# Storing every weight by partitions in DRAM, in a streamed transformer block on eight cores

## The chip, the cores and the metric

The kernel runs on one Trainium2 chip, on all 8 of its cores at once. Each core has its own copy of the inputs in DRAM and computes 64 of the 512 tokens; nothing is sent between cores. The metric is the device time in microseconds of the slowest core; the median of 3 runs is compared.

## The reference

One block of a network with batch 1, 512 tokens and width 2048, all in float32:

```python
mod = silu(c) @ w_mod + b_mod                      # 2048 -> 6 x 2048
h = rms_norm(x, pre_mix_norm) * (1 + sc1) + sh1
proj = h @ w_in                                    # 2048 -> 9728
y_a = sliding_window_sink_attention(q_a, k_a, v_a, sinks) @ w_branch_a
y_b = hgrn2_output(hgrn2_chunkwise(q_b, f_b, i_b, lb), g_b) @ w_branch_b
merged = sigmoid(gate_a) * y_a + sigmoid(gate_b) * y_b
x = x + g1 * rms_norm(merged @ w_out, post_mix_norm)
h = rms_norm(x, pre_ffn_norm) * (1 + sc2) + sh2
a, b = split(h @ w_ffn_up)                         # 2048 -> 2 x 5504
y = (gelu(causal_conv3(a)) * b) @ w_ffn_down       # 5504 -> 2048
x = x + g2 * rms_norm(y, post_ffn_norm)
```

## The kernel before

**One stream of weights.** Every core reads all the weights. They are cut into pieces of 2 MB, 128 partitions by 4096 float32 values (16 KB in each partition); the pieces of `w_in_half` are 1 MB, with 8 KB in each partition. The pieces pass through a ring of five slots in the on-chip memory, `weight_ring`. The order of the stream is written out in `stream_order`: pieces of `w_mod` (48 of them) mixed with `w_in` (32) and `w_in_half` (12), then `w_a` (4), `w_b` (4), `w_out` (8), one last piece of `w_mod`, then `w_up` (43) and `w_down` (21 and a half). The first 8 pieces of `w_in` (numbers 0 to 7) come in the head of the stream, 8 more beside the `w_in_half` pieces, and the 16 gate pieces together, just ahead of `w_a`.

**Who issues and who waits.** `load(n)` in the program of SP (SyncE) issues piece n. It waits until the piece that was in the slot before has been used: `mod_steps` for a piece of `w_mod`, which VectorE multiplies into `mod_acc` (line 770), and `piece_done` for all others, which TensorE uses as matmul operands (lines 474 to 512, 419, 586, 692, 669). Then line 373 issues one transfer for the piece, and the users wait on `landed[slot]`. All piece transfers are on one queue and are served by the core's 16 DMA engines.

**How a weight lies in DRAM.** `IN_SHAPES` gives the shapes. All weights but one are stored as (pieces, 128, 4096): a piece is 2 MB in one run, and the rows of two neighbouring partitions are 16 KB apart. `w_down` alone is stored as (128, 688 x 128): the row of one partition holds its part of all pieces, so a piece is 128 runs of 16 KB that begin 344 KB apart. The input `x_t` is also stored by partitions, 32 KB each, and is loaded in four quarters of 8 KB per partition.

Of the kernel before, what the change touches and what calls it, by code (L numbers as in the profile page):

```python
# [29 lines left out]
P = 128  # L30
# [5 lines left out]
L = OWN + HALO  # L36
# [10 lines left out]
FB = DFF // P  # L47
# [3 lines left out]
NLEV = 2 + len(LEVELS)  # L51

PIECE = 4096
SLOTS = 5
WIDE = PIECE // KT
UNITS = PIECE // P
QUAD = 4
# [19 lines left out]
MODS = len(MOD_PIECES)  # L77
# [3 lines left out]
IN_FIRST, IN_Q, IN_I, IN_F, IN_QB, IN_G, IN_GA, IN_GB, IN_END = 0, 4, 8, 12, 20, 24, 28, 36, 44  # L81

IN_HALVES = IN_QB - IN_I
UP_GROUPS = -(-FB // QUAD)
DOWN_UNITS = KT * FB
# [102 lines left out]
def block_kernel(nc, x_t, x_loc, vecs, tabs, sinks, att_bias, lev_mask, w_mod, w_in, w_in_half, w_a, w_b, w_out, w_up,  # L188
                 w_down, out):
    with ExitStack() as ctx:  # L190
# [67 lines left out]
        mod = sb("mod", [P, 6 * KT])  # L258
# [97 lines left out]
        @block.sync  # L356
        def _(sp):
            def load(n):

                kind, k = STREAM[n]  # L360
                if BEFORE[n] is not None:
                    old = STREAM[BEFORE[n]]
                    if old[0] == "mod":
                        sp.wait_ge(mod_steps, MOD_STEPS * (old[1] + 1))
                    else:
                        sp.wait_ge(piece_done, PE_NO[old] + 1)
                if kind == "down":
                    src = w_down[:, k * PIECE:min((k + 1) * PIECE, DOWN_UNITS * P)]
                elif kind == "in":
                    src = w_in[k] if k < IN_I else w_in_half[k - IN_I] if k < IN_QB else w_in[k - IN_HALVES]  # L370
                else:
                    src = dict(mod=w_mod, a=w_a, b=w_b, out=w_out, up=w_up)[kind][k]
                sp.dma_start(ring[:, SLOT[n], 0:src.shape[1]], src).then_inc(landed[SLOT[n]], 16)

            sp.dma_start(vec[:], vecs).then_inc(vec_landed, 16)
            load(0)
            for q in range(4):
                k = slice(q * QUARTER * T, (q + 1) * QUARTER * T)
                sp.dma_start(flat(h_t)[:, k], x_t[:, k]).then_inc(x_landed[q], 16)
            for n in range(1, len(STREAM)):  # L380
                if STREAM[n] == ("in", IN_Q):
                    sp.dma_start(tab[:], tabs).then_inc(tab_landed, 16)
                    sp.dma_start(sink[:], sinks).then_inc(sink_landed, 16)
                    sp.dma_start(flat(prob), att_bias).then_inc(bias_landed, 16)
                    sp.dma_start(flat(masks[:]), lev_mask).then_inc(mask_landed, 16)
                if STREAM[n] == ("a", 0):

                    sp.wait_ge(misc_done, M_STATE[HH - 1] + 1)
                    sp.dma_start(flat(x2), x_loc).then_inc(own_landed, 16)
                load(n)  # L390
            for half in range(2):
                sp.wait_ge(out_ready, half + 1)
                sp.dma_start(out[:, half * KT // 2 * OWN:(half + 1) * KT // 2 * OWN],
                             flat(y2[:, half * KT // 2:(half + 1) * KT // 2, :])).then_inc(out_stored, 16)
            sp.wait_ge(out_stored, 32)
# [919 lines left out]

IN_SHAPES = dict(
    x_t=(P, KT * T), x_loc=(P, KT * L), vecs=(P, VECS), tabs=(P, TABS), sinks=(L, AH), att_bias=(L, AH * KEYS),
    lev_mask=(L, NLEV * L), w_mod=(MODS, P, PIECE), w_in=(IN_END - IN_HALVES, P, PIECE),
    w_in_half=(IN_HALVES, P, PIECE // 2), w_a=(4, P, PIECE), w_b=(4, P, PIECE),
    w_out=(8, P, PIECE), w_up=(FB, P, PIECE), w_down=(P, DOWN_UNITS * P))  # L1320


def build_program(nc):
# [97 lines left out]
```

## Time and profile before

| | us |
|---|---|
| median of 3 runs | 1101.2 (1099.92 to 1105.43) |
| the profiled execution, its time | 1099.7 |
| its span, on the slowest core | 1097.8 (all cores: 1089.8 to 1097.8) |

The profile is of one execution on its slowest core, core 0. A queue's share is the time that its packets took, as a share of the span of 16 DMA engines. The chain of waits is the chain of work that ended last, followed back from the end, so a DMA in it is a transfer from its issue to its landing. In a table of stretches, DMA share is the mean busy share of the 16 DMA engines and GB/s is what they moved.

### The profile page before, as it was taken

How to read it: one execution, taken by the hardware profiler on the slowest of the kernel's cores; microseconds unless marked ns; L12 is line 12 of the kernel's file. 1: busy time of each engine (PE TensorE's matmuls, PEld its weight loads, DVE VectorE, ACT ScalarE, POOL GpSimd, SP SyncE). 2: the span in 40 equal slices, each digit the busy share in tenths (PEclk: the TensorE clock that was granted, in tenths of full speed). 3: DMA queues.
4: the chain of work that ended last, by engine and by line, in shares of the span. 5: the costliest groups of instructions: out<-in, count | busy, mean ns of one | idle time of the engine just before them, and what ended most of it. 6: DMA issues, size and time to landing. Idle time of an engine off the chain costs nothing.

```text
span 1097.8 us, 25388 instructions; the slowest of 8 cores (1089.8 to 1097.8 us)
## 1 busy us (share of the span) xinstructions
PE 926.1 (84%) x11850; PEld 766.3 (70%) x11850; DVE 392.6 (36%) x755; ACT 150.8 (14%) x304; POOL 0.6 (0%) x8
## 2 busy tenths in 40 slices
PE   3687878899999999989799999888687776877886
PEld 1344447799894455688799999887676665766775
DVE  1777844465347778634213100411111111200001
ACT  3100011031002355432101000010000000100000
POOL 0000000000000000000000000000000000000000
PEclk9898988899999999989898999699999999899899
DMA  9999999969999999999999999899999999999994
GB/s 287 330 335 337 338 315 326 340 237 314 341 346 340 324 339 339 337 340 329 327 341 334 338 341 339 287 328 326 334 338 339 338 340 335 331 329 340 339 337 165
DMA packets 26543, 357.34 MB, mean 325 GB/s; under 512 B 3011, under 2 KB 3267, under 8 KB 3717
## 3 DMA queue, kind: packets, MB, share of 16 engines
q1 hardware_dynamic: 26439, 355.73, 96.6%
q8 instruction: 93, 1.52, 0.5%
q14 instruction: 11, 0.09, 0.0%
HBM read 355.19 MB, written 0.52 MB: 324 GB/s over the span
## 4 chain that ended last, share of the span: by engine, by line
DMA 52%; PE 36%; DVE 8%; issue 2%; ACT 1%; SPq 0%; DVEq 0%; ACTq 0%
PE bank L419 18%; DMA weight_ring<-w_mod 17%; DMA weight_ring<-w_up 15%; DMA weight_ring<-w_in 10%; DMA weight_ring<-w_down 10%; DVE mod_acc L770 6%; PE bank L669 6%; PE bank L692 4%; PE bank L512 4%; PE bank L678 1%; ACT region_t L1157 1%; PE bank L488 1%; PE bank L503 1%; PE bank L652 1%; PE bank L443 0%
## 5 line engine op out<-in xcount | busy, mean ns | idle before, releaser
L770 DVE SCALAR_TENSOR_TENSOR mod_acc<-weight_ring,c_silu,mod_acc 128x512 f32<-128x512 f32 x352 | 237.4, 744 | 94.2 <-DMA weight_ring<-w_mod 94.1
L419 PE MATMUL bank<-region_x,weight_ring 128*64 128x68 f32 (+1 forms) x3456 | 221.5, 247 | 25.8 <-DMA weight_ring<-w_in 23.9
L419 PEld LDWEIGHTS bank<-region_x,weight_ring 128*64 128x64 f32 (+1 forms) x3456 | 214.5, 160 | 32.9 <-issue 18.7
L692 PE MATMUL bank<-region_v,weight_ring 128*64 128x68 f32 x2752 | 102.9, 235 | 56.2 <-DMA weight_ring<-w_up 45.7
L692 PEld LDWEIGHTS bank<-region_v,weight_ring 128*64 128x64 f32 x2752 | 97.1, 147 | 63.9 <-DMA weight_ring<-w_up 52.4
L669 PE MATMUL bank<-weight_ring,region_x 128*64 128x128 f32 x1376 | 92.9, 291 | 30.7 <-DMA weight_ring<-w_down 30.7
L586 PE MATMUL bank<-region_x,weight_ring 128*128 128x512 f32 x256 | 111.3, 594 | 0.0
L669 PEld LDWEIGHTS bank<-weight_ring,region_x 128*64 128x64 f32 x1376 | 83.3, 146 | 36.3 <-DMA weight_ring<-w_down 34.9
L669 PE MATMUL bank<-weight_ring,region_v 128*64 128x128 f32 x1376 | 89.2, 283 | 2.1 <-issue 2.1
L586 PEld LDWEIGHTS bank<-region_x,weight_ring 128*128 128x128 f32 x256 | 48.1, 190 | 58.5 <-issue 58.4
L669 PEld LDWEIGHTS bank<-weight_ring,region_v 128*64 128x64 f32 x1376 | 78.3, 142 | 5.6 <-issue 2.6
L1058 DVE TENSOR_TENSOR region_f<-bank,tab 128x264 f32<-128x264 f32 (+1 forms) x11 | 4.7, 426 | 164.9 <-PE bank L692 164.9
L1284 ACT COPY region_f<-bank 128x128 f32<-128x128 f32 x59 | 15.7, 266 | 342.1 <-PE bank L669 342.1
L512 PE MATMUL bank<-weight_ring,region_x 128*128 128x128 f32 x512 | 59.0, 276 | 0.6 <-issue 0.6
L512 PEld LDWEIGHTS bank<-weight_ring,region_x 128*128 128x128 f32 x512 | 57.7, 192 | 1.7 <-issue 1.6
L488 PE MATMUL bank<-weight_ring,region_x 128*128 128x512 f32 x128 | 57.1, 599 | 0.0
L1097 DVE TENSOR_SCALAR region_v<-bank,post 128x64 f32<-128x64 f32 x16 | 4.5, 284 | 125.8 <-ACT region_v L1311 125.8
L488 PEld LDWEIGHTS bank<-weight_ring,region_x 128*128 128x128 f32 x128 | 23.7, 190 | 29.9 <-issue 29.9
L443 PEld LDWEIGHTS bank<-ones,mod_acc 128*64 128x64 f32 x512 | 18.6, 154 | 20.3 <-DVE mod_acc L770 16.7
L474 PE MATMUL bank<-region_x,weight_ring 128*128 128x192 f32 x64 | 18.7, 459 | 15.9 <-DVE region_x L805 15.9
L443 PE MATMUL bank<-ones,mod_acc 128*64 128x1 f32 x512 | 19.7, 207 | 13.2 <-DVE mod_acc L770 13.2
L457 PE MATMUL bank<-region_f,ones 128*128 128x512 f32 x32 | 15.4, 644 | 16.6 <-ACT region_f L1127 16.6
(157 smaller groups left out, 614.2 us busy)
## 6 DMA issues: line engine op xcount, KB each, us to landing
weight_ring<-w_mod SPq DMA_DIRECT2D x48, 2048.0 KB, 19.0
weight_ring<-w_up SPq DMA_DIRECT2D x43, 2048.0 KB, 26.1
weight_ring<-w_in SPq DMA_DIRECT2D x32, 2048.0 KB, 22.3
weight_ring<-w_down SPq DMA_DIRECT2D x21, 2048.0 KB, 26.6
weight_ring<-w_out SPq DMA_DIRECT2D x8, 2048.0 KB, 17.0
weight_ring<-w_in_half SPq DMA_DIRECT2D x12, 1024.0 KB, 14.6
weight_ring<-w_a SPq DMA_DIRECT2D x4, 2048.0 KB, 23.9
weight_ring<-w_b SPq DMA_DIRECT2D x4, 2048.0 KB, 21.3
```

Of the source, the lines that this page charges most:

```text
L419: i = mm(b[r:r + cols, at * WIN:at * WIN + wide], w[:, kt, n * P + r:n * P + r + cols], src(kt)[:, 0:wide], start=kt == 0, stop=kt == kts - 1)
L443: i = mm(sums[r:r + P // 2, tile:tile + 1], mod_acc[:, n % 2, c + r:c + r + P // 2], ones[:, 0:1], start=c < width, stop=c + width >= MOD_W)
L457: i = mm(b[:], ones[:], sq_in[:, n % 3, half * T:(half + 1) * T], start=n == half == 0, stop=2 * n + half == KT - 1)
L474: m = mm(bk[:, n * KEYS:(n + 1) * KEYS], wk[:, i, n * P:(n + 1) * P], h_t[:, kt, 0:KEYS], start=kt == n == 0, stop=kt == KT - 1, skip_grou ...
L488: m = mm(proj_bank(T_FIRST + t)[:], h_t[:, kt, t * P:(t + 1) * P], wi[:, i, :], start=kt == 0, stop=kt == KT - 1)
L503: m = mm(b[0:L, e * KEYS:(e + 1) * KEYS], q_att[r, i, :], k_att[r, i // 4, :], start=True, stop=True)
L512: i = mm(b[:, t * P:(t + 1) * P], h_t[:, kt, t * P:(t + 1) * P], w[:, kt, :], start=kt == 0, stop=kt == KT - 1)
L586: i = mm(b[:], w[:, kt, :], h_t[:, kt, :], start=kt == 0, stop=kt == KT - 1)
L669: return mm(tile_bank(n)[r:r + OWN, 0:P], x, w, start=kt < 2, stop=kt >= kts - 2)
L692: i = mm(group_bank(j)[r:r + P // 2, at * WIN:at * WIN + NARROW], w[:, kt, r:r + P // 2], window(h2_row, kt)[:, 0:NARROW], start=kt == 0, ...
L770: STT(dst, src, c_silu[:, kt:kt + 1], dst, ALU.mult, ALU.add).then_inc(mod_steps, 1)
L1284: act.copy(part_sum[:, n % 2, :], b).then_inc(summed, 1)
```

## The change

All weights but `w_down` are stored transposed in their first two axes: from (pieces, 128, 4096) to (128, pieces x 4096). A piece is then a slice of columns, 128 runs of 16 KB (8 KB in `w_in_half`), one run for each partition. The step between the runs of one piece is the length of a partition's row: 768 KB in `w_mod`, 512 KB in `w_in`, 96 KB in `w_in_half`, 64 KB in `w_a` and `w_b`, 128 KB in `w_out`, 688 KB in `w_up`. The rearrangement is done by the host before the launch. The order of the stream, the slots, the waits, the size of the pieces and all arithmetic stay.

```diff
                 if kind == "down":
                     src = w_down[:, k * PIECE:min((k + 1) * PIECE, DOWN_UNITS * P)]
-                elif kind == "in":
-                    src = w_in[k] if k < IN_I else w_in_half[k - IN_I] if k < IN_QB else w_in[k - IN_HALVES]
+                elif kind == "in" and IN_I <= k < IN_QB:
+                    src = w_in_half[:, (k - IN_I) * PIECE // 2:(k - IN_I + 1) * PIECE // 2]
                 else:
-                    src = dict(mod=w_mod, a=w_a, b=w_b, out=w_out, up=w_up)[kind][k]
+                    at = (k - IN_HALVES if kind == "in" and k >= IN_QB else k) * PIECE
+                    src = {"mod": w_mod, "in": w_in, "a": w_a, "b": w_b, "out": w_out, "up": w_up}[kind][:, at:at + PIECE]
                 sp.dma_start(ring[:, SLOT[n], 0:src.shape[1]], src).then_inc(landed[SLOT[n]], 16)
...
-    lev_mask=(L, NLEV * L), w_mod=(MODS, P, PIECE), w_in=(IN_END - IN_HALVES, P, PIECE),
-    w_in_half=(IN_HALVES, P, PIECE // 2), w_a=(4, P, PIECE), w_b=(4, P, PIECE),
-    w_out=(8, P, PIECE), w_up=(FB, P, PIECE), w_down=(P, DOWN_UNITS * P))
+    lev_mask=(L, NLEV * L), w_mod=(P, MODS * PIECE), w_in=(P, (IN_END - IN_HALVES) * PIECE),
+    w_in_half=(P, IN_HALVES * PIECE // 2), w_a=(P, 4 * PIECE), w_b=(P, 4 * PIECE),
+    w_out=(P, 8 * PIECE), w_up=(P, FB * PIECE), w_down=(P, DOWN_UNITS * P))
...
+    by_partition = lambda w: lay(w.transpose(1, 0, 2).reshape(P, -1))
```

## Rows read from the trace of the kernel before

**Rows 1.** The page: its first line, and the DMA queue of all loads.

```profile
span 1097.8 us, 25388 instructions; the slowest of 8 cores (1089.8 to 1097.8 us)
...
q1 hardware_dynamic: 26439, 355.73, 96.6%
```

**Rows 2.** The page: shares of the chain that ended last.

```profile
DMA 52%; PE 36%; DVE 8%; issue 2%; ACT 1%; SPq 0%; DVEq 0%; ACTq 0%
PE bank L419 18%; DMA weight_ring<-w_mod 17%; DMA weight_ring<-w_up 15%; DMA weight_ring<-w_in 10%; DMA weight_ring<-w_down 10%; DVE mod_acc L770 6%; PE bank L669 6%; PE bank L692 4%; PE bank L512 4%; PE bank L678 1%; ACT region_t L1157 1%; PE bank L488 1%; PE bank L503 1%; PE bank L652 1%; PE bank L443 0%
```

**Rows 3.** The chain in order of time: start us, us, what.

```profile
175.12 22.47 DMA weight_ring<-w_in
...
329.26 17.71 DMA weight_ring<-w_mod
...
508.85 27.64 DMA weight_ring<-w_in
...
757.73 23.31 DMA weight_ring<-w_up
...
957.39 27.45 DMA weight_ring<-w_down
```

**Rows 4.** The page: transfers by tensor, count, KB each, median us from issue to landing.

```profile
weight_ring<-w_mod SPq DMA_DIRECT2D x48, 2048.0 KB, 19.0
weight_ring<-w_up SPq DMA_DIRECT2D x43, 2048.0 KB, 26.1
weight_ring<-w_in SPq DMA_DIRECT2D x32, 2048.0 KB, 22.3
weight_ring<-w_down SPq DMA_DIRECT2D x21, 2048.0 KB, 26.6
weight_ring<-w_out SPq DMA_DIRECT2D x8, 2048.0 KB, 17.0
weight_ring<-w_in_half SPq DMA_DIRECT2D x12, 1024.0 KB, 14.6
weight_ring<-w_a SPq DMA_DIRECT2D x4, 2048.0 KB, 23.9
weight_ring<-w_b SPq DMA_DIRECT2D x4, 2048.0 KB, 21.3
```

**Rows 5.** Line 373 alone: issue time on SP, ns min/median/max.

```profile
L373 SPq DMA_DIRECT2D weight_ring<-w_up x43: 327/328/328, 664.7 to 926.6; - x43
...
L373 SPq DMA_DIRECT2D weight_ring<-w_down x22: 327/328/328, 932.2 to 1065.2; - x22
```

**Rows 6.** DMA packets of core 0 in 760:950, then in 965:1065.

```profile
DMA packets 4378, 63.78 MB, mean 336 GB/s; under 512 B 484, under 2 KB 484, under 8 KB 484
...
DMA packets 2318, 33.74 MB, mean 337 GB/s; under 512 B 259, under 2 KB 259, under 8 KB 259
```

**Rows 7.** Stretches of core 0: busy us by engine, PEclk, DMA share, GB/s.

```profile
8.00:30.00 22.00, 13.44 (x28) 6.05 (x29) 4.86 (x8) 9.62 (x9) 0.00 (x0) 1.00 1.00 328
...
60.00:140.00 80.00, 69.02 (x337) 37.95 (x337) 59.66 (x104) 4.45 (x6) 0.00 (x0) 0.91 1.00 337
...
450.00:535.00 85.00, 71.48 (x1114) 69.05 (x1112) 38.55 (x71) 30.49 (x40) 0.00 (x0) 0.96 1.00 333
...
600.00:690.00 90.00, 85.76 (x1338) 82.35 (x1338) 12.32 (x23) 3.17 (x7) 0.00 (x0) 0.99 1.00 340
760.00:950.00 190.00, 141.13 (x2942) 129.69 (x2941) 28.64 (x112) 10.50 (x38) 0.00 (x0) 0.95 1.00 336
965.00:1065.00 100.00, 77.41 (x1066) 70.28 (x1066) 3.13 (x11) 4.98 (x23) 0.00 (x0) 0.91 1.00 337
```

**Rows 8.** The same columns for core 2.

```profile
760.00:950.00 190.00, 146.48 (x3048) 136.12 (x3047) 28.95 (x114) 10.75 (x39) 0.00 (x0) 0.94 1.00 336
965.00:1075.00 110.00, 84.24 (x1206) 75.54 (x1206) 3.70 (x13) 5.58 (x26) 0.00 (x0) 0.95 0.99 340
```

**Rows 9.** Transfers issued in 450:535.

```profile
weight_ring<-w_in SPq DMA_DIRECT2D x12, 2048.0 KB, 24.9
```

More of the change, by code:

```diff
@@ L1398 @@
         ffn_conv_w)], axis=1))
+    by_partition = lambda w: lay(w.transpose(1, 0, 2).reshape(P, -1))
     shared = dict(
         vecs=vecs, sinks=lay(np.broadcast_to(arr(attn_sinks)[0][head_order()], (L, AH))), lev_mask=level_masks(),
-        w_mod=mods, w_in=w_in_p, w_in_half=pieces(half, P),
-        w_a=pieces(by_head(arr(w_branch_a)[0]), QUAD * P), w_b=pieces(arr(w_branch_b)[0], QUAD * P),
-        w_out=pieces(arr(w_out)[0], WIDE), w_up=pieces(up, WIDE), w_down=lay(down))
+        w_mod=by_partition(mods), w_in=by_partition(w_in_p), w_in_half=by_partition(pieces(half, P)),
+        w_a=by_partition(pieces(by_head(arr(w_branch_a)[0]), QUAD * P)),
+        w_b=by_partition(pieces(arr(w_branch_b)[0], QUAD * P)),
+        w_out=by_partition(pieces(arr(w_out)[0], WIDE)), w_up=by_partition(pieces(up, WIDE)), w_down=lay(down))
     padded = np.concatenate([np.zeros((T, D), np.float32), arr(x)[0]])
```

## The prediction

> **What bounds the kernel now.** I read the page first: the profiled execution has a span of 1097.8 us on core 0, and the queue with all loads holds the 16 DMA engines for 96.6% of it [rows 1]. A kernel like that moves with the rate of its transfers, and a change of where weights lie in DRAM can touch nothing else. Second, the chain of waits: 52% of it is DMA, 36% TensorE, 8% VectorE, and the DMA part is w_mod, w_up, w_in and w_down with 17, 15, 10 and 10% [rows 2]. Third, the same chain in order of time, to see which stretches a transfer sets. The reader is to see where DMA steps stop and begin again: the chain has w_mod and w_in landings until 175.12 + 22.47 = 197.6 us, is mostly TensorE's until 329.26, is DMA's again until 508.85 + 27.64 = 536.5, is TensorE's until 757.73, then DMA's to the end, with w_down from 957.39 [rows 3]. Stretches that a transfer sets and that this change touches are therefore about 198 + 207 + 200 = 605 us. In the 220 us between 537 and 757 TensorE is in front: in 600:690 it is busy 85.8 of 90 us at a clock of 0.99 [rows 7], and w_out lands 17.0 us after its issue where w_up takes 26.1 [rows 4], so pieces lie ready there and a small change of rate is taken up by the ring.
>
> Fourth, the stretches by rate, because w_down is already stored in the new way and w_up in the old. In 760:950, all w_up, core 0 moves 336 GB/s; in 965:1065, all w_down, 337, both at a DMA share of 1.00 [rows 7]. That pair is the nearest thing to a measurement of the change inside the profile of before.
>
> **The change part by part.** No instruction is added or removed. The moved bytes are 139 pieces of 2.097 MB and 12 of 1.049 MB [rows 4]: 304 MB, or 905 us of DMA at 336 GB/s.
>
> Issue on SP: a strided piece could cost SP more. It doesn't: the median issue is 328 ns for w_up and 328 ns for w_down [rows 5]. Cost 0. SP has no work but this and its waits for slots.
>
> Packets: a piece in one 2 MB run could go in larger packets than 128 runs, so that the change would add packets. The two stretches say no: 63.78 MB in 4378 packets is 14.6 KB for each with w_up, 33.74 MB in 2318 is 14.6 KB with w_down, small semaphore packets included [rows 6]. Both go by 16 KB rows of one partition already. Cost 0, and no gain.
>
> The rate of a 16 KB row that has its neighbour far away instead of adjacent: on core 0 it is 337 against 336, +0.3%. On core 2 it is 340 against 336, +1.2% [rows 8]. But contiguous pieces reach 340 too, on core 0 in 600:690 [rows 7], and 333 in 450:535, so a per cent of difference between stages is there with one layout. I take the rate as unchanged for w_mod, w_up, w_in_half, w_a, w_b and w_out, with 0 to 1.2% of gain as the one bound: 605 us x 0.003 = 1.8 us by core 0, x 0.012 = 7.3 us by core 2. I take 0 because core 0 is the slowest core and shows almost none.
>
> The step between rows is not that of w_down in all tensors. w_down's 344 KB is an odd multiple of 8 KB and w_up's 688 KB an odd multiple of 16 KB, but w_in gets exactly 512 KB, a power of two, and so do w_out, w_a and w_b with less. DMA engines that work through equal rows in step would then ask at the same time for addresses that differ in high bits only, which could fall on the same part of the memory. The trace has no row with such a step at 16 KB rows. The nearest is the load of x_t in 8:30, 8 KB rows at a step of 32 KB, mixed with w_mod: 328 GB/s against 337 in 60:140, 2.7% less [rows 7]; its smaller rows and the start are reasons as good as the step. From below the cost is 0 (w_down). How much of w_in lies where it counts: 8 pieces in the head up to 198 us, 12 issued in 450:535 [rows 9], and I allow 3 of the 8 between: 23 pieces, 48.2 MB, 144 us at 336 GB/s; the rest, w_a, w_b and w_out lie where TensorE is in front. By x_t's row that costs 144 x 0.027 = 3.9 us. I take 0 as the likeliest, as the row nearest in size of rows and in step is w_down's, and keep 3.9 us and more for the range.
>
> Here a rule of the Trainium skill speaks against the change: "DMA: Bandwidth & Descriptors", section "Latency and other measured facts", reports for copies of 128 rows of 16 KB between DRAM tensors 214 GB/s at full rate, 207 at a row pitch of 512 KB, 164 at 2 MB and 103 at 4 MB. No run here shows that yet. By its 207 against 214, an estimate, w_in would lose 3.4%, 144 x 0.034 = 4.9 us, and the time would be 1106; by the trace's rows alone it stays 1101.
>
> Sum: 0 (issue) + 0 (packets) + 0 (rate). The profiled execution took 1099.7 us, 1.9 over its span, and 1.5 below the median of 1101.2 that the runs show. The forecast is 1099.7 + 0 = 1099.7 by the profile's own time and 1101 on the scale of the medians. A difference under 0.5%, 5.5 us, is about what a measurement of this kernel can't tell from none: 1095.7 to 1106.7 counts as the same.
>
> **The rivals.** *The power of two costs more* (slower). Place: w_in, above all the 16 gate pieces ahead of 536 us, where TensorE already waits for them, and the w_in pieces of the head. It decides from 5.5 us on, so when w_in runs 3.8% or more below 336 GB/s, at 323 or less. At 300 GB/s it costs 144 x 0.12 = 17 us, 1118. For it: no row here proves such a step harmless. The Trainium skill's rule above is this rival in its mild form, and its 164 GB/s at 2 MB shows that it can grow. Against it: w_in has 128 rows of the very size that w_down reads without loss, and the ring queues several pieces, so engines drift apart. Chance 0.3, all other losses included.
>
> *The new layout is a bit better* (faster). If core 2's 340 against 336 is the layout and not the stage, 605 us x 0.012 = 7.3 us come off: 1094. For it: the fastest w_down stretch is above its w_up stretch on both cores shown. Against it: core 0 shows 0.3%, and w_b and w_out reach 340 in the old layout. Beyond that, TensorE takes over in more places, so it gives no more than this. Chance 0.2.
>
> *The change doesn't reach the engines at all*: if rows of 16 KB are what each packet moves in either case, the memory may see no difference, and the time is 1101. This is the mechanism of the forecast itself. What speaks for it are the equal packets [rows 6]; nothing in the trace speaks against it. With small gains and losses that stay inside 5.5 us its chance is 0.5.
>
> **How the numbers follow.** Faster 0.2, same 0.5, slower 0.3. The range reaches down past the faster rival's 1094 by the 3 us that stage rates scatter, to 1091, and up to the 1118 at which w_in runs at 300 GB/s; I leave 0.07 below and 0.13 above it. The likeliest case's own range is 1096 to 1106.
>
> **What the profile after would show.** Packets, 26439 on the loads' queue, and the 328 ns issues stay; if packets rise, the second step was wrong. 760:950 stays within 334 to 340 GB/s; a rise to 340 or more on most cores is the faster rival. The stretch with w_in alone, 450:535 before, keeps 333 GB/s and landings of about 25 us; if it falls below 323, landings grow to 27 us and more, the first w_mod piece of each later stage comes late, and TensorE's wait for w_in grows, the power of two is what costs. If w_mod (768 KB) or w_up (688 KB) slow down as well, it is the distance between rows and not the power of two, against what w_down shows; a loss of 3% in all would give 605 x 0.03 = 18 us, and the prediction would be wrong in its main step.

## The result and the profile after

The changed kernel takes 1105.04 us (median of 20 runs) against 1101.95 for the kernel before (20 runs): a ratio of 1.003, with a 95% interval of 1.0019 to 1.0041. By the ratio that is 3.3 us more: small, but its interval leaves out 1. It lies within the 0.5% that the prediction called the same, yet the forecast of no shift is wrong. The profiled execution took 1104.25 us, with a span of 1102.4 on core 2. Ratios here leave out the executions in which the cores of one half of the chip ran longer at a lower clock.

The profile after, first the page, for the loads' queue, the chain and the transfers (us from issue to landing last):

```profile
span 1102.4 us, 25388 instructions; the slowest of 8 cores (1093.1 to 1102.4 us)
...
q1 hardware_dynamic: 26439, 355.73, 96.4%
...
DMA 57%; PE 31%; DVE 8%; issue 2%; ACT 1%; SPq 0%; DVEq 0%
...
weight_ring<-w_mod SPq DMA_DIRECT2D x48, 2048.0 KB, 19.2
weight_ring<-w_up SPq DMA_DIRECT2D x43, 2048.0 KB, 26.0
weight_ring<-w_in SPq DMA_DIRECT2D x32, 2048.0 KB, 24.0
weight_ring<-w_down SPq DMA_DIRECT2D x21, 2048.0 KB, 26.5
weight_ring<-w_out SPq DMA_DIRECT2D x8, 2048.0 KB, 21.4
```

The same 26439 packets [rows 1] carry the same bytes. Core 2 is the slowest now and core 0 was before, so the two pages are of different cores, and two readings that suggest themselves are of the core and not of the change. The chain is 57% DMA here and was 52% on core 0 [rows 2], but core 2 had 49% before and core 0 has 48% now; as the mean of the eight cores it goes from 51.6 to 53.4%. And w_out's 17.0 us [rows 4] were core 0's alone: the other seven cores had 20.5 to 22.1 before, and all have 18.2 to 21.5 now. What holds on all cores is w_in: the mean of the cores' medians goes from 22.5 to 23.3 us.

The line that issues the pieces, on SP of core 2 (ns min/median/max, then first and last start in us):

```profile
L374 SPq DMA_DIRECT2D weight_ring<-w_up x43: 327/328/328, 672.0 to 930.6; - x43
...
L374 SPq DMA_DIRECT2D weight_ring<-w_down x22: 327/328/328, 936.8 to 1068.5; - x22
```

This view dates the loss. The issue costs 328 ns as before. The first w_up piece is issued at 672.0 us instead of 664.7, the last piece of w_down at 1068.5 instead of 1065.2 [rows 5]. These again are two different cores. As means of the eight cores the first w_up piece goes from 663.8 to 668.6 us, the first w_down piece from 930.4 to 932.4 and the last from 1061.0 to 1063.6: 4.8 us are lost ahead of w_up, 2.8 come back over w_up, and 0.6 are lost again over w_down. Stretches of core 0, then of core 2, after (columns as before):

```profile
60.00:140.00 80.00, 70.65 (x333) 39.46 (x332) 60.20 (x105) 4.07 (x5) 0.00 (x0) 0.88 0.99 334
450.00:535.00 85.00, 74.85 (x1122) 71.17 (x1120) 36.47 (x68) 28.56 (x39) 0.00 (x0) 0.96 0.98 326
600.00:690.00 90.00, 85.76 (x1347) 82.27 (x1343) 12.32 (x22) 3.18 (x7) 0.00 (x0) 1.00 1.00 337
760.00:950.00 190.00, 144.33 (x3000) 132.88 (x3001) 28.64 (x112) 10.77 (x39) 0.00 (x0) 0.95 1.00 339
965.00:1065.00 100.00, 76.13 (x1054) 68.67 (x1052) 3.34 (x12) 5.11 (x24) 0.00 (x0) 0.93 1.00 339
```

```profile
450.00:535.00 85.00, 74.32 (x1032) 68.39 (x1030) 41.65 (x76) 28.16 (x37) 0.00 (x0) 0.94 0.99 327
...
760.00:950.00 190.00, 140.81 (x3006) 128.77 (x3005) 28.25 (x111) 10.54 (x39) 0.00 (x0) 0.97 0.99 339
```

In 450:535, the stretch of w_in, core 0 falls from 333 to 326 GB/s; in 760:950, all w_up, it rises from 336 to 339 [rows 7], and core 2 from 336 to 339 as well [rows 8]. As the mean of the eight cores, 450:590 falls from 336.4 (335 to 338) to 326.0 (325 to 327), 3.1%, and 760:950 rises from 336.6 (336 to 337) to 338.4 (338 to 339), 0.5%. Neither pair of ranges overlaps. Where a transfer is waited for, the chain of core 2 shows it, first before, then after:

```profile
510.94 24.61 DMA weight_ring<-w_in
535.69 14.74 PE bank L419 x192
```

```profile
487.06 26.25 DMA weight_ring<-w_in
...
521.36 25.25 DMA weight_ring<-w_in
546.75 14.09 PE bank L420 x192
560.85 26.19 DMA weight_ring<-w_a
587.18 6.18 PE bank L420 x96
```

Before, the transfers gave this core's chain over to TensorE at 535.6 us, and core 0's at 536.5 [rows 3]. Now w_in is waited for until 546.6, and after it w_a once more, until 587.0: with a slower w_in, the stretch that a transfer sets can reach further into what had been TensorE's. It doesn't on every core: w_a is in the chain of three cores now, of one before, and of six in the run below in which w_in alone is changed.

### The profile page after: what moved, and what is told of

Same layout as the page of the kernel before. It is cut to its first block, busy times and chain, and to the rows that moved or that the text cites. A ratio compares the mean times of both kernels' runs of the same rounds, so it can differ in the third digit from the quotient of the medians.

```text
span 1102.4 us, 25388 instructions; the slowest of 8 cores (1093.1 to 1102.4 us)
## 1 busy us (share of the span) xinstructions
PE 923.9 (84%) x11850; PEld 763.0 (69%) x11850; DVE 392.7 (36%) x755; ACT 150.7 (14%) x304; POOL 0.6 (0%) x8
## 3 DMA queue, kind: packets, MB, share of 16 engines
q1 hardware_dynamic: 26439, 355.73, 96.4%
## 4 chain that ended last, share of the span: by engine, by line
DMA 57%; PE 31%; DVE 8%; issue 2%; ACT 1%; SPq 0%; DVEq 0%
DMA weight_ring<-w_mod 18%; PE bank L420 14%; DMA weight_ring<-w_up 14%; DMA weight_ring<-w_down 12%; DMA weight_ring<-w_in 9%; DVE mod_acc L771 6%; PE bank L670 5%; PE bank L513 4%; PE bank L693 3%; DMA weight_ring<-w_a 2%; DMA weight_ring<-w_in_half 2%; PE bank L587 1%; PE bank L653 1%; PE bank L679 1%; ACT region_t L1158 1%
## 5 line engine op out<-in xcount | busy, mean ns | idle before, releaser
L420 PEld LDWEIGHTS bank<-region_x,weight_ring 128*64 128x64 f32 (+1 forms) x3456 | 216.8, 161 | 38.6 <-issue 20.9
L670 PEld LDWEIGHTS bank<-weight_ring,region_x 128*64 128x64 f32 x1376 | 86.1, 150 | 30.9 <-DMA weight_ring<-w_down 29.4
L670 PE MATMUL bank<-weight_ring,region_v 128*64 128x128 f32 x1376 | 86.3, 277 | 2.2 <-issue 2.2
L670 PEld LDWEIGHTS bank<-weight_ring,region_v 128*64 128x64 f32 x1376 | 75.3, 138 | 5.6 <-issue 2.8
```

The source lines that it names most:

```text
L420: i = mm(b[r:r + cols, at * WIN:at * WIN + wide], w[:, kt, n * P + r:n * P + r + cols], src(kt)[:, 0:wide], start=kt == 0, stop=kt == kts - 1)
L670: return mm(tile_bank(n)[r:r + OWN, 0:P], x, w, start=kt < 2, stop=kt >= kts - 2)
```

## Experiments

The variants share one small helper: a table gives, for each weight, how many pieces of room a partition's row has; 0 means that the weight lies by pieces, as in the kernel before. Written with it, the changed kernel is `"mod": 48, "in": 32, "half": 12, "a": 4, "b": 4, "out": 8, "up": 43`. Room beyond the pieces there are is padding that is never read. The arithmetic is the reference's in all but the two stream kernels. Three theories stood against each other: the power-of-two step of w_in (A), the mere distance of the rows (B), and a shift of TensorE's stages against its clock (C).

**Only w_in by partitions.**

```diff
-ROW = {"mod": 48, "in": 32, "half": 12, "a": 4, "b": 4, "out": 8, "up": 43}
+ROW = {"mod": 0, "in": 32, "half": 0, "a": 0, "b": 0, "out": 0, "up": 0}
```

> Only w_in is stored by partitions, with its 512 KB from one partition's row to the next; all other weights lie by pieces as before. Theory A (the power-of-two step slows the reads of w_in): 450:600 drops from about 337 to about 327 GB/s on nearly all cores, the rest stays as before, and the time is 4 to 6 us over before, 1.004 to 1.0055. Theory B (rows far apart are slow to read in whatever tensor): the same drop, as w_in is the tensor, so this run alone does not part A from B. Theory C (the 3 us come from elsewhere, as the stages of TensorE shifted against the clock): 450:600 stays at 334 to 338, time within 0.2% of before.

Measured: 1106.36 us against 1099.16, ratio 1.0073 (1.0044 to 1.0102). 450:590 runs at 325.4 GB/s as the mean of eight cores. This one tensor costs about 8 us (5 to 11), more than the whole change, and more than the 4 to 6 that theory A had priced. So the rest of the change must give something back. In this run the last w_in_half piece is issued at 425.1 us and the first of w_a at 558.5; in the next three runs, on the same chip and without the 512 KB step, at 419.5 to 420.9 and at 549.8 to 550.9 (means of eight cores). So some 5 us go while w_in's first 16 pieces are loaded and some 3 in the 16 gate pieces, as far as single profiles can say in which w_mod lies differently too.

**All but w_in by partitions.**

```diff
-ROW = {"mod": 48, "in": 32, "half": 12, "a": 4, "b": 4, "out": 8, "up": 43}
+ROW = {"mod": 48, "in": 0, "half": 12, "a": 4, "b": 4, "out": 8, "up": 43}
```

> All weights by partitions except w_in, which lies by pieces as before. A: 450:600 is back at 336 to 338 GB/s, w_up keeps the 339 of the changed kernel against 336.5, and the time is 1 to 3 us under before, 0.997 to 0.999. B: w_mod, w_up, w_out are as slow as w_in was, so the time stays 1 us or more over before. C: as the changed kernel, 1.002 to 1.004.

Measured: 1096.10 us, ratio 0.9973 (0.995 to 0.9997). 450:590 is back at 339.6 GB/s. That is the number of theory A. B is out for all tensors but w_in, since rows 688 and 768 KB apart cost nothing, and C is out.

**w_in padded from 512 to 528 KB.**

```diff
-ROW = {"mod": 48, "in": 32, "half": 12, "a": 4, "b": 4, "out": 8, "up": 43}
+ROW = {"mod": 48, "in": 33, "half": 12, "a": 4, "b": 4, "out": 8, "up": 43}
```

> The changed kernel with the rows of w_in padded from 32 to 33 pieces, so that the step is 528 KB instead of 512 KB; no other edit. A: 450:600 goes from 327 to 336 to 340 GB/s and the time to 0.996 to 0.999 of before. B: a row 16 KB further away changes nothing: 327 GB/s, 1.002 to 1.004. C: likewise 1.002 to 1.004.

Measured: 1095.36 us, ratio 0.997 (0.9949 to 0.999), w_in at 339.0 GB/s in 450:590. Rows 16 KB further apart cure the loss: it is the step, not the distance. This version is faster than the kernel before and than the changed one. With all else by partitions, the step of 512 KB thus costs 1.003 - 0.997, or 6.6 us, each ratio being taken against runs of the kernel before made beside it. The stretches 450:590 and 760:950 of core 0, with w_in alone at 512 KB and then with w_in padded:

```profile
450.00:590.00 140.00, 126.56 (x1869) 121.20 (x1867) 52.25 (x99) 33.33 (x45) 0.00 (x0) 0.94 0.99 328
760.00:950.00 190.00, 143.83 (x2976) 132.24 (x2975) 28.67 (x112) 10.51 (x38) 0.00 (x0) 0.95 1.00 339
```

```profile
450.00:590.00 140.00, 128.42 (x1888) 123.00 (x1887) 52.88 (x101) 35.00 (x47) 0.00 (x0) 0.94 1.00 340
760.00:950.00 190.00, 146.18 (x3072) 134.90 (x3070) 28.67 (x112) 11.05 (x40) 0.00 (x0) 0.95 1.00 339
```

The reader is to see that only w_in's stretch differs. Also that w_up reaches 339 in the first of them although it lies by pieces there, on this chip: the rates of stages compare only between runs on one chip.

**All padded.**

```diff
-ROW = {"mod": 48, "in": 32, "half": 12, "a": 4, "b": 4, "out": 8, "up": 43}
+ROW = {"mod": 49, "in": 33, "half": 13, "a": 5, "b": 5, "out": 9, "up": 43}
```

> The changed kernel with one piece of padding in the rows of w_mod (48 to 49), w_in (32 to 33), w_in_half (12 to 13), w_a and w_b (4 to 5) and w_out (8 to 9), so that no step is a multiple of 32 KB but that of half pieces, 104 KB. A, if 768 KB (three times a power of two) costs a little too: w_mod in 60:140 goes from 333 back to 337 or more and the time is 1 to 3 us under the run with w_in padded alone. A, if 768 KB is harmless: the same time as that run. B and C: 1.002 to 1.004.

Measured: 1096.07 us, ratio 0.9977 (0.9963 to 0.9991), the same as with w_in padded alone; 60:140 moves 331.5 GB/s and not 337. The steps of 768, 128, 96 and 64 KB need no cure, to within some 2 us. (The 104 KB of w_in_half are no multiple of 32 KB either.)

**The kernel before again, and w_up alone.**

```diff
-ROW = {"mod": 48, "in": 32, "half": 12, "a": 4, "b": 4, "out": 8, "up": 43}
+ROW = {"mod": 0, "in": 0, "half": 0, "a": 0, "b": 0, "out": 0, "up": 43}
```

> The kernel before once more, for a profile on the same chip as the runs beside it. The stage rates of the padded variants (450:590 at 339 GB/s, 760:950 at 339 to 340) are above those of the first profile of before (336, 336.5) also in tensors that were stored by pieces in the run with w_in alone changed (340 and 337 with w_up by pieces). If the chip or the execution makes that difference, this profile shows 339 in 450:590 and 338.5 in 760:950; if the layout makes it, 336 and 336.5.

> Only w_up is stored by partitions (688 KB step), all else by pieces. If the run with all but w_in changed gained its 3 us through w_up (87 to 90 MB, the largest tensor), this run is at 0.997 to 0.999. If w_up's layout is worth nothing and the gain comes from w_mod, w_out, w_a and w_b, or is no gain at all, it is within 0.1% of before.

Measured on one chip: the kernel before against itself 0.9995 (0.9962 to 1.0027), and its stages at 339.2 GB/s in 450:590 and 340.0 in 760:950, well over the first profile's 336.4 and 336.6. So chips or executions differ by 1% in their rates. w_up alone: 0.9984 (0.9956 to 1.0013), inconclusive. Its rate in 760:950 is 341.1 GB/s against the 340.0, and w_up's stretch, from its first piece to the first of w_down, takes 260.3 us against 262.7 (means of eight cores).

**w_in at a step of 1 MB.**

```diff
-ROW = {"mod": 48, "in": 32, "half": 12, "a": 4, "b": 4, "out": 8, "up": 43}
+ROW = {"mod": 0, "in": 64, "half": 0, "a": 0, "b": 0, "out": 0, "up": 0}
```

> The changed kernel with the rows of w_in padded from 32 to 64 pieces: a step of 1 MB, a power of two once more, where 33 pieces (528 KB) cured it. If the power of two is what costs, a larger one costs as much or more: 450:590 at 327 GB/s or below, time 1.003 or more of before; by the ladder of the Trainium skill (207, 164 and 103 GB/s at 512 KB, 2 MB and 4 MB), an estimate, the loss could double, 315 GB/s and 1.01. If 512 KB itself was special, 1 MB runs at 339 GB/s and 0.997.

The kernel that ran is not quite the one expected: w_in has its step of 1 MB, but all other weights lie by pieces. So it is to be compared with the run with w_in alone at 512 KB. Measured: ratio 1.0373 (1.0302 to 1.0445, from two executions), some 41 us where 512 KB cost 8, far more than the doubling I had allowed. Its profiled execution took 1160.27 us, well over those two, so I compare only stretches within it; core 0:

```profile
450.00:590.00 140.00, 115.89 (x1329) 98.60 (x1328) 63.50 (x111) 41.15 (x55) 0.00 (x0) 0.89 1.00 290
760.00:950.00 190.00, 148.51 (x3152) 137.72 (x3150) 28.65 (x112) 12.66 (x42) 0.00 (x0) 0.96 1.00 340
```

w_in at 290 GB/s beside w_up, by pieces, at 340 in the same execution, with the DMA engines busy all the time in both. Over the eight cores w_in's stretch is at 267 to 294 and w_up's at 339 to 342. Twice the distance is no argument for the loss, as 688 and 768 KB are free; twice the power of two is.

**The disputed cost by itself.** SP streams pieces from one large tensor through the same ring, seen with different steps; no other engine works, and the output is only a copy of part of x.

```python
def rows(step, k):
    width = step * PIECE
    at = k % max(step, 1) * PIECE
    return big[0:P * width].rearrange("(p f) -> p f", p=P)[:, at:at + PIECE]
```

> No part of the block is computed: SP alone streams 32 pieces of 2 MB through the ring of five slots, in 14 phases with all transfers landed between them, on all 8 cores; it leaves out everything else and copies a part of x to the output. Steps from row to row, in order: by pieces, 64, 80, 128, 512, 528, 688, 768, 784, 1024, 1040, 2048, 2064 KB, by pieces. Power-of-two theory: by pieces, 80, 528, 688, 784, 1040 and 2064 KB take the same, about 32 x 2.097 MB / 340 GB/s = 197 us and 2 us of landing; 512 KB about 3% more, 1024 and 2048 KB more than that, 64, 128 and 768 KB at most 1% more. Distance theory: the time grows with the step and padding changes nothing.

Measured, on SP of core 0: start us, us over which the 32 pieces were issued, line. A phase's time is the distance to the next one's start. The phases from L62 on are 128, 512, 528, 688, 768, 784, 1024, 1040, 2048, 2064 KB and by pieces.

```profile
605.25 167.70 SPq L62 DMA_DIRECT2D weight_ring<-big  x32
802.17 186.45 SPq L66 DMA_DIRECT2D weight_ring<-big  x32
1018.93 167.27 SPq L70 DMA_DIRECT2D weight_ring<-big  x32
1215.20 167.09 SPq L74 DMA_DIRECT2D weight_ring<-big  x32
1411.99 168.27 SPq L78 DMA_DIRECT2D weight_ring<-big  x32
1609.46 167.79 SPq L82 DMA_DIRECT2D weight_ring<-big  x32
1805.88 271.31 SPq L86 DMA_DIRECT2D weight_ring<-big  x32
2119.46 166.94 SPq L90 DMA_DIRECT2D weight_ring<-big  x32
2315.68 326.01 SPq L94 DMA_DIRECT2D weight_ring<-big  x32
2694.88 168.44 SPq L98 DMA_DIRECT2D weight_ring<-big  x32
2891.99 169.51 SPq L102 DMA_DIRECT2D weight_ring<-big  x32
3089.81 0.35 SPq L105 DMA_DIRECT2D out_t<-y  x1
```

512 KB takes 1018.93 - 802.17 = 216.8 us where 528 KB takes 196.3; 1024 KB takes 313.6 where 1040 KB takes 196.2; 2048 KB takes 379.2 where 2064 KB takes 197.1. As means of eight cores: 220, 295 and 342 us for the three powers of two (2048 KB takes 377 to 382 us on cores 0 to 3 and 298 to 310 on cores 4 to 7, for which I have no reason), 196 to 199 for 528, 688, 768, 784, 1040 and 2064 KB, 197 for 128. The distance theory is out. But 512 KB costs 12% here and 3% in the block. A hint stands within the phase; core 0, its first and a later stretch (last number GB/s):

```profile
810.00:870.00 60.00, 0.00 (x0) 1.00 1.01 284
960.00:1020.00 60.00, 0.00 (x0) 1.00 0.95 319
```

The stream starts at 284 GB/s just after a pause, when nothing is in flight and all 16 engines begin anew, and ends at 319 with the draining of its last pieces, 327 in 930:990: w_in's rate in the block. It isn't so clear on every core; core 4 still moves 298 GB/s in 960:990.

**Streams without a pause.** The same kernel with other phases. The first eight follow each other without `pause()`; computing is left out as before.

```diff
             for k in range(COUNT):
                 dst, sem = slot()
                 sp.dma_start(dst, rows(32, k)).then_inc(sem, 16)
-            pause()
             for k in range(COUNT):
                 dst, sem = slot()
                 sp.dma_start(dst, rows(33, k)).then_inc(sem, 16)
```

> SP streams pieces again, and nothing of the block is computed. First 8 phases of 32 pieces with no pause between them: by pieces, 688 KB, by pieces, 688, 512, 528, 512, by pieces. Then all transfers land, and 6 phases follow with such a pause after each: 512, by pieces, 688, 512, by pieces, 688. In the first streams the 512 KB phase moved about 285 GB/s just after its pause and 325 at its end. If the loss is that of engines walking equal rows in step, and they drift apart in a queue that never runs empty, the 512 KB phases without a pause run at about 325 GB/s from their start (some 205 us for 32 pieces), as w_in does inside the block, and those after a pause at 300 (220 us). If the step alone sets the rate, all four 512 KB phases take the same. For the far smaller gain: if rows far apart at an odd step are read better than a piece of 2 MB in one run, the 688 KB phases take 1% less than those by pieces (196 against 198 us) in both parts; if that was the place in the first streams, there is no order.

Measured, core 0, from the fourth phase on: 688, 512, 528, 512 KB and by pieces without a pause, then 512 KB, by pieces, 688, 512 KB and by pieces after one each:

```profile
583.62 189.86 SPq L59 DMA_DIRECT2D weight_ring<-big  x32
779.02 199.20 SPq L62 DMA_DIRECT2D weight_ring<-big  x32
984.80 190.13 SPq L65 DMA_DIRECT2D weight_ring<-big  x32
1180.38 203.49 SPq L68 DMA_DIRECT2D weight_ring<-big  x32
1390.19 195.45 SPq L71 DMA_DIRECT2D weight_ring<-big  x32
1614.21 195.06 SPq L75 DMA_DIRECT2D weight_ring<-big  x32
1847.13 173.65 SPq L79 DMA_DIRECT2D weight_ring<-big  x32
2050.80 170.22 SPq L83 DMA_DIRECT2D weight_ring<-big  x32
2250.24 184.08 SPq L87 DMA_DIRECT2D weight_ring<-big  x32
2467.78 170.60 SPq L91 DMA_DIRECT2D weight_ring<-big  x32
```

Without a pause the 512 KB phases take 205.8 and 209.8 us on core 0 (207 each over eight cores), 5% above the 197 of 528 KB; after a pause they take 232.9 and 217.5 (229 and 223). Four of the 32 pieces that land in a phase without a pause are still the previous phase's, so its loss is some 12 us, an estimate, against 30 and 26 over the 688 KB phases after a pause. The pause about doubles the loss, while 688 KB takes 196 us without one and 198 with it. The place in `big` is the same in all four 512 KB phases, so it is no reason. And by pieces, without a pause and between others, a phase takes 199.2 us against 196.7 and 195.7 for the two of 688 KB (means of eight cores); after a pause each, 204.4 and 200.6 against 198.8 and 197.4. The old layout is 1.5% slower, or a little more, than rows far apart at a harmless step.

**w_in padded alone, and the changed kernel again, on one chip.**

```diff
-ROW = {"mod": 48, "in": 32, "half": 12, "a": 4, "b": 4, "out": 8, "up": 43}
+ROW = {"mod": 0, "in": 33, "half": 0, "a": 0, "b": 0, "out": 0, "up": 0}
```

> Only w_in is stored by partitions, with rows padded to 33 pieces (528 KB); all else by pieces. The run with w_in alone at 512 KB took 1.0073 of before. If the power-of-two step is the whole cost, this run is at 0.998 to 1.000 and w_in moves at 338 GB/s or more in 450:590; if rows far apart cost anything in w_in, it stays over 1.002.

> The changed kernel once more, beside the run with w_in alone padded, on one chip: 1.002 to 1.005 of before, and 3 to 6 us over that run, with w_in at 326 to 328 GB/s in 450:590.

Measured: 0.9998 (0.9973 to 1.0024) for w_in padded alone, with 337.5 GB/s in 450:590, and 1.0023 (1.0007 to 1.004) for the changed kernel, with 326.5. The two runs differ by 0.25%, 3 us, the lower end of the 3 to 6 expected. On this one chip w_up in 760:950 moves 336.8 GB/s by pieces (336 to 337) and 338.0 by partitions (338 on every core). Core 0, first w_in padded alone, then the changed kernel:

```profile
450.00:590.00 140.00, 126.62 (x1919) 122.41 (x1917) 50.35 (x97) 34.14 (x47) 0.00 (x0) 0.95 0.99 337
760.00:950.00 190.00, 144.48 (x3040) 132.36 (x3036) 28.50 (x112) 10.78 (x39) 0.00 (x0) 0.96 1.00 337
```

```profile
450.00:590.00 140.00, 124.29 (x1853) 117.28 (x1851) 54.22 (x101) 32.94 (x44) 0.00 (x0) 0.95 0.99 327
760.00:950.00 190.00, 145.10 (x3022) 134.35 (x3018) 28.62 (x112) 10.78 (x39) 0.00 (x0) 0.94 1.00 338
```

## Why the prediction was wrong

**What bounds the kernel** held: the chain is still mostly DMA, and time followed the rate of the loads. The borders of the stretches moved, though. I had counted w_a and w_out as covered by TensorE; with a slow w_in, w_a came onto the chain of three cores, and of six with w_in alone changed. And w_out's 17.0 us, which I read as pieces lying ready, were those of core 0 alone, 20.5 to 22.1 on the others.

**Issue and packets** held: 328 ns and 26439 packets, both unchanged.

**The step that failed is the one on the distance between rows.** For w_in I took 0 because w_down's row was nearest in size and step, and kept 3.9 us for the range. The runs put it at 8 us (5 to 11) with w_in alone, by a 3.1% drop of its rate in 450:590. Nearest in kilobytes was the wrong measure: what counts is the power of two in the step, and w_down's 344 KB and w_up's 688 KB have only 8 and 16 KB of it. In w_mod's 768 KB it is 256 KB, and that loses nothing in the stream (197.5 us); between this and 512 KB nothing was tried. The x_t row that I set aside came close in size, 2.7%, but I take that for luck: no run has its step of 32 KB by itself, and a stream at the nearest step, 64 KB, takes 200 us where the harmless steps take 196 to 199. My weight of 144 us was also short: 3.1% of it is 4.5 us, and of all 32 pieces, 67.1 MB or 200 us, it is 6.2. The issue times of the run with w_in alone place more than half of the loss in the first 16 pieces, of which I had counted 11; that each of them slows down, no stretch with w_in alone shows.

**The rule of the Trainium skill** ("DMA: Bandwidth & Descriptors", "Latency and other measured facts") should have had more weight than I gave it. Its 3.4% for 512 KB is near what the block shows (3.1%), though this case's pure stream of loads loses 5% in a queue that never runs empty and 12% or more after a pause. Its cure by padding holds (528 KB restores the rate), and its loss at 2 MB, 164 of 214 GB/s, is milder than that of the pure stream, 342 us against 199. The page calls the mechanism an inference: streams that walk equal rows in step fall on the same channels. The pause experiment fits the part "in step", since only history changes in it, but no view shows the engines in step or apart; which part of the memory they meet in, no run here shows.

**The rate of all other rows** was the second mis-sized term. I took 0, and core 0's 0.3% as the lower bound of a gain. The slowest core was a poor witness: over all eight cores of the profile before, 760:950 moves 336.6 GB/s and 965:1065 340.0, 1.0% apart. Not all of that is the layout, as with w_up by partitions the two are still 338.4 and 339.8. With w_in out of the way the rest gains 0.3% of the time, 3 us: three runs at 0.997 to 0.998, the largest interval ending at 0.9997, though all three are of one chip and share the runs of before that they are measured against. The streams show 1.5% of rate between pieces and 688 KB. Both rivals' mechanisms were at work at once, each at about half or less of the price I had put on it (w_in at 326 GB/s and not at 300, 3 us of gain and not 7), and the measured 3.3 us is near their sum, 8 - 3 = 5, whose uncertainty is 3 us. That the time stayed in the band "the same" is luck: w_in's 8 us alone would have left it, at 1109, and the two cancel in part.

Open: which tensors bring the 3 us, and why 16 KB rows one after another are read a little slower than rows far apart. A good part may be w_up's. Its stretch is shorter by partitions than by pieces in each of four comparisons, by 2.8 us in the profiles before and after, and by 1.5, 2.4 and 1.4 us between runs on one chip (265.0 and 263.5, 262.7 and 260.3, 266.3 and 264.9). But the w_down stretch behind it, which isn't changed, is 0.4 to 1.8 us longer in these pairs, so how much of it reaches the end isn't shown.

## What to carry to other kernels

When a matrix is stored by partitions, look at the step between two partitions' rows before the time: in these runs a step of 512 KB, 1 MB or 2 MB slowed the loads, and one piece of padding per row gave it back. In a kernel bound by loads, price each tensor by its own step and not by the average of the layout, and check with the GB/s of the stretch in which that tensor alone is read. A total that barely moves can hold two effects of opposite sign; changing one tensor at a time parts them.

## What the hardware showed that was not expected

- The loss depends on history: the same 512 KB stream took 229 and 223 us after a pause, and 207 twice in a queue that never ran empty.
- At 1 MB the loss is a third of the rate in the pure stream (295 us against 198 at 1040 KB) and 3.7% of the whole kernel, from one tensor of 67 MB.
- A contiguous 2 MB piece is not the fastest thing to read: 199.2 us for 32 of them against 196.2 for rows 688 KB apart.
- The rates of one kernel's stages differ by about 1% between profiles: 336.4 and 339.2 GB/s in 450:590 for the kernel before.
